# Order of GpSimd's transfer requests in the modulation phase of a one-core decoder layer

## Chip, cores and metric

The kernel runs on one core of one Trainium2 chip. The metric is device time in microseconds (us) of one execution. The profile is of one further execution of the same program; its times are us from the start of its span.

## What is computed

The reference is one hybrid decoder layer (gated linear attention and retention heads side by side, then a mixture of experts), each half modulated by a condition vector `c`. Cut to what matters here:

```python
mod = jax.nn.silu(c) @ w_ada[l] + b_ada[l]
sh1, sc1, g1, sh2, sc2, g2 = jnp.split(mod[:, None, :], 6, axis=-1)
h = rmsnorm(x, norm1[l]) * (1.0 + sc1) + sh1
x = x + g1 * hybrid_mixer(h, positions, w_in[l], ...)
h = rmsnorm(x, norm2[l]) * (1.0 + sc2) + sh2
x = x + g2 * moe_ffn(h, ...)
return rmsnorm(x, norm_f)
```

`x` is 2048 rows of 1024 floats, `w_ada` is 1024 x 6144, `w_in` 1024 x 3600.

## The kernel before

The program is a row of phases, each a block in which the five engines run their own lists of instructions and meet at the end: modulation, projection, mixer, routing, experts, finish. Between two blocks all engines pass a barrier, which none passes before every engine is through with its own list, final waits included; then the block's semaphores are cleared and the next block begins.

**The modulation phase** (`phase_modulation`, its heading lines up to L291) computes the first four of twelve 512-column chunks of `mod`, that is `sh1` and `sc1`, which the projection needs. Chunk n of `w_ada` is 1024 x 512 floats. It is loaded in two halves, `w_in[n][0]` and `w_in[n][1]` (these are the semaphores that count their arrival), of 1 MiB each.

- **SP** asks for `c`, for the constants, and then for the eight halves of `w_ada` in order, with no wait between them (L220 to L225).
- **ScalarE** computes exp(-c), and asks for the biases and `norm1` (L231, L232).
- **VectorE** makes silu(c), spreads it over 128 columns, and for each finished chunk adds the bias out of PSUM (L270) and, for chunks 2 and 3, forms the scale `A1` (L273). Its list ends with a wait for the second of these.
- **TensorE** multiplies (L289): eight products of 128x512 for each chunk, four for each half, every product shown as two instructions. It waits for a half before the half's first product.
- **GpSimd** fills two tiles (L237, L238: a tile of ones for a later phase, and a tile `mod_zero` of zeros). Then it asks for transfers that are for others: the first two tiles of `x` (512 KiB each) and the first two chunks of the projection's weights `w_in` (2 MiB each, tile `early_w_raw`), so that these are in place when the projection begins, and three stores of `mod_zero` into DRAM, to the spare last 128 rows of the tables `h2` and `y` (512 KiB and twice 256 KiB), which routing and the experts use much later. Before these requests stand waits for arrivals of `w_ada` halves, which set when each goes out. Its list ends with a wait for the three stores (`zero_out`, 48).

SP's transfers go over the queue q1, ScalarE's over q10, GpSimd's over q0. All run on the same 16 DMA engines.

**The projection phase** (`phase_projection`) starts with ScalarE's sums of squares of the two `x` tiles (L405), then normalisation on VectorE (L471 to L475), TensorE's transposes (L539), and the splits of the first weight chunk (L401, L466). It waits for both `x` tiles and the first weight chunk at once, for the second weight chunk only after the third row tile. Its SP, ScalarE, VectorE, TensorE and GpSimd lists are not touched. GpSimd's first instruction there is a fill of `pro_rank` (L333).

Of the kernel before, what the change touches and what calls it, by code (L numbers as in the profile page):

```python
# [31 lines left out]
N = 512  # L32
# [28 lines left out]
def w_in_column(chunk):  # L61

    return chunk * N + (RANK if chunk * N >= GLR else 0)
# [76 lines left out]
def tiles_of(ap):  # L140

    return ap.rearrange("o (t p) d -> p (o t) d", p=P)


def rows_of(ap):

    return ap.rearrange("o (s p) n -> p (o s) n", p=P)


def row(ap, n=P):  # L150

    return ap.rearrange("o n -> (o n)").partition_broadcast(n)
# [40 lines left out]
def phase_modulation(nc, k, A, keep):  # L193


    FIRST = 4
    HK = KD // 2
    c_row, neg, den, silu_row = (k.sb(n, [KD, P]) for n in ("c_row", "exp_neg_c", "den", "silu_row"))
    silu = keep["silu"]
    silu_rep = k.sb("silu_rep", [P, KD, P])  # L200
    w = k.sb("w_ada", [P, FIRST, KD, N])
    b = k.sb("b_ada", [P, 2 * D])
    scale = k.sb("scale", [P, D])
    norm1 = k.sb("norm1", [P, D])
    zero = k.sb("zero", [P, D])
    acc = k.ps("acc", [P, 2, N])
    turned = k.ps("turned", [P, N])
    c_in, b_in, const_in, exp_done, dve_step, row_ready, row_turned = k.sems(
        "c_in b_in const_in exp_done dve_step row_ready row_turned")
    silu_ready, acc_full, acc_read, scale_ready = k.sems("silu_ready acc_full acc_read scale_ready")  # L210
    zero_set, zero_out = k.sems("zero_set zero_out")
    w_in = [[k.sem(f"w_in{n}{half}") for half in range(2)] for n in range(FIRST)]
    w_dram = rows_of(A["w_ada"])
    ones, ident = keep["const"]("ones"), keep["const"]("ident")

    with nc.Block() as block:

        @block.sync
        def _(sp):
            sp.dma_start(c_row[:], A["c"].rearrange("o (s p) -> (o s) p", p=P)).then_inc(c_in, 16)  # L220
            sp.dma_start(keep["const_all"][:], A["const"][:, 0:CONST_SHARED]).then_inc(const_in, 16)
            for n in range(FIRST):
                for half in range(2):
                    rows = slice(half * HK, (half + 1) * HK)
                    sp.dma_start(w[:, n, rows], w_dram[:, rows, n * N:(n + 1) * N]).then_inc(w_in[n][half], 16)  # L225

        @block.scalar
        def _(act):
            act.wait_ge(c_in, 16)
            nc.scalar.activation(neg[:], c_row[:], ACT.Exp, scale=-1.0).then_inc(exp_done, 1)  # L230
            act.dma_start(b[:], row(A["b_ada"][:, 0:2 * D])).then_inc(b_in, 16)  # L231
            act.dma_start(norm1[:], row(A["norm1"])).then_inc(b_in, 16)  # L232

        @block.gpsimd
        def _(pool):

            nc.gpsimd.memset(keep["glr_t"][:], 1.0).then_inc(zero_set, 1)  # L237
            nc.gpsimd.memset(zero[:], 0.0).then_inc(zero_set, 1)  # L238

            pool.wait_ge(w_in[1][1], 16)  # L240
            for i in range(2):
                pool.dma_start(keep["x"][:, i], tiles_of(A["x"])[:, i:i + 1]).then_inc(keep["x_in"][i], 16)
            for c in range(2):
                pool.wait_ge(w_in[c + 2][0], 16)
                col = w_in_column(c)
                pool.dma_start(keep["w_raw"][:, c], rows_of(A["w_in"])[:, :, col:col + N]).then_inc(keep["raw_in"][c], 16)

            pool.wait_ge(zero_set, 2)
            pool.dma_start(keep["h2"][S:ROWS, :], zero[:]).then_inc(zero_out, 16)
            for half in range(2):  # L250
                pool.dma_start(keep["y"][half][S:ROWS, :], zero[:, 0:N]).then_inc(zero_out, 16)
            pool.wait_ge(zero_out, 48)

        @block.vector
        def _(dve):
            step = Steps(dve, dve_step)
            dve.wait_ge(exp_done, 1)
            step(nc.vector.tensor_scalar(den[:], neg[:], 1.0, None, ALU.add))
            step(nc.vector.reciprocal(neg[:], den[:]))
            nc.vector.tensor_tensor(silu_row[:], c_row[:], neg[:], ALU.mult).then_inc(row_ready, 1)  # L260
            dve.wait_ge(row_turned, 1)
            step(nc.vector.tensor_copy(silu[:], turned[:, 0:KD]))
            for s in range(KD):
                nc.vector.tensor_scalar(silu_rep[:, s], ones, silu[:, s:s + 1], None, ALU.mult).then_inc(silu_ready, 1)
            dve.wait_ge(b_in, 32)
            for n in range(FIRST):
                dve.wait_ge(acc_full, n + 1)
                cols = slice((n % 2) * N, (n % 2 + 1) * N)
                out = keep["sh1"] if n < 2 else scale
                nc.vector.tensor_tensor(out[:, cols], acc[:, n % 2], b[:, n * N:(n + 1) * N], ALU.add).then_inc(acc_read, 1)  # L270
                if n >= 2:
                    dve.wait_ge(acc_read, n + 1)
                    nc.vector.scalar_tensor_tensor(out=keep["A1"][:, cols], in0=scale[:, cols], scalar=1.0,  # L273
                                                   in1=norm1[:, cols], op0=ALU.add, op1=ALU.mult).then_inc(scale_ready, 1)
            dve.wait_ge(scale_ready, 2)

        @block.tensor
        def _(pe):
            pe.wait_ge(const_in, 16)
            pe.wait_ge(row_ready, 1)  # L280
            nc.tensor.transpose(turned[:, 0:KD], silu_row[:], ident[0:KD, 0:KD]).then_inc(row_turned, 1)
            pe.wait_ge(silu_ready, KD)
            for n in range(FIRST):
                if n >= 2:
                    pe.wait_ge(acc_read, n - 1)
                for s in range(KD):
                    if s % HK == 0:
                        pe.wait_ge(w_in[n][s // HK], 16)
                    mm = nc.tensor.matmul(acc[:, n % 2], silu_rep[:, s], w[:, n, s], start=(s == 0), stop=(s == KD - 1))  # L289
                mm.then_inc(acc_full, 1)  # L290
# [1780 lines left out]
```

## Time and profile before

| | us |
|---|---|
| median of 3 runs | 4440.29 |
| lowest, highest | 4439.41, 4441.91 |
| the profiled execution | 4445.28 |
| its span, first to last instruction | 4443.7 |
| TensorE busy | 3998.1 |
| VectorE busy | 2431.6 |
| ScalarE busy | 1573.4 |
| GpSimd busy | 749.7 |

The span is the time from the first to the last instruction. The 1.6 us between it and the execution's own time lie around it. Busy time of an engine leaves out waits and requests for transfers, but GpSimd's row counts its requests. The times of the phases that matter here: the modulation phase is from 0 to the first instructions after the barrier at 47.7 us; the projection's first transposes are at 55.0 us.

### The profile page before, as it was taken

Reading aid. Unit: us, or ns where it says so; the run is one execution under the profiler, and the core shown is the slowest. Engines: PE = TensorE matmul, PEld = TensorE weight load, DVE = VectorE, ACT = ScalarE, POOL = GpSimd, SP = SyncE. Lnnn points to the kernel's source line nnn. Section 1 sums busy time; section 2 is a strip of 40 time slices with the busy share of each in tenths; the row PEclk is TensorE's granted clock in tenths of the full one; section 3 lists DMA queues with packets and bytes.
Section 4 is the critical chain, followed back from the end, with each engine's and each line's share of the span. In section 5 each row is a group of like instructions: output and inputs, shape, how many; then the busy total and the mean of one; then the engine's idle time right before and its main releaser. Section 6 shows DMA issues by size and latency. Waiting matters only on the chain. (4 is left out here: it accounts for less than half of the span.)

```text
span 4443.7 us, 64529 instructions
## 1 busy us (share of the span) xinstructions
PE 3998.1 (90%) x18375; PEld 3255.1 (73%) x18376; DVE 2431.6 (55%) x3422; ACT 1573.4 (35%) x2327; POOL 749.7 (17%) x728
## 2 busy tenths in 40 slices
PE   6998997666699499999999999999999999999994
PEld 4886885555576387787888778887888878888873
DVE  4122221999566547546457656658656565544653
ACT  2213221555322135424235434435434344322432
POOL 1010010555122211012011111111111111110101
PEclk8999998777799699999999999999999999999997
DMA  6342343232322358647358758759756566643735
GB/s 225 113 164 78 131 151 122 87 116 90 117 95 108 128 150 269 210 138 240 112 146 270 237 165 262 221 161 326 230 168 218 170 231 201 210 119 109 234 133 175
DMA packets 339975, 758.60 MB, mean 171 GB/s; under 512 B 30443, under 2 KB 30741, under 8 KB 335301
## 3 DMA queue, kind: packets, MB, share of 16 engines
q1 hardware_dynamic: 279492, 587.17, 38.6%
q0 software_dynamic: 57680, 160.07, 13.5%
q10 hardware_dynamic: 2736, 10.49, 0.6%
q8 instruction: 41, 0.67, 0.1%
q14 instruction: 26, 0.21, 0.0%
HBM read 649.54 MB, written 108.07 MB: 170 GB/s over the span
## 5 line engine op out<-in xcount | busy, mean ns | idle before, releaser
L1664 ACT CAST exp_w_hi<-exp_w_raw 128x1024 fp32r<-128x1024 f32 x840 | 860.7, 1051 | 949.3 <-PE exp_bank_acc L114 834.5
L1757 DVE TENSOR_TENSOR exp_w_lo<-exp_w_raw,exp_w_hi 128x1024 fp32r<-128x1024 f32 x840 | 978.0, 1217 | 64.5 <-ACT exp_w_hi L1664 59.6
L112 PE MATMUL exp_bank_acc<-exp_w_hi,exp_x_hi 128*128 128x512 f32 x2528 | 999.8, 395 | 15.0 <-DVE exp_w_lo L1757 12.9
L114 PE MATMUL exp_bank_acc<-exp_w_hi,exp_x_lo 128*128 128x512 f32 x2528 | 988.6, 391 | 0.0
L113 PE MATMUL exp_bank_acc<-exp_w_lo,exp_x_hi 128*128 128x512 f32 x2528 | 987.7, 391 | 0.0
L112 PEld LDWEIGHTS exp_bank_acc<-exp_w_hi,exp_x_hi 128*128 128x128 f32 x2528 | 477.0, 189 | 117.3 <-issue 15.8
L1646 POOL DMA_INDIRECT y_rows<-exp_act_row,exp_token x123 | 195.6, 1590 | 2147.1 <-DVE exp_act_row L1827 2100.5
L114 PEld LDWEIGHTS exp_bank_acc<-exp_w_hi,exp_x_lo 128*128 128x128 f32 x2528 | 476.5, 188 | 101.3
L113 PEld LDWEIGHTS exp_bank_acc<-exp_w_lo,exp_x_hi 128*128 128x128 f32 x2528 | 477.2, 189 | 95.7
L112 PE MATMUL exp_bank_acc<-exp_w_hi,exp_a_hi 128*128 128x512 f32 x1264 | 508.0, 402 | 15.0 <-DVE exp_a_lo L1815 9.1
L114 PE MATMUL exp_bank_acc<-exp_w_hi,exp_a_lo 128*128 128x512 f32 x1264 | 494.4, 391 | 0.0
L113 PE MATMUL exp_bank_acc<-exp_w_lo,exp_a_hi 128*128 128x512 f32 x1264 | 493.8, 391 | 0.0
L112 PE MATMUL pro_bank_acc<-pro_w_hi,pro_h_hi 128*128 128x512 f32 x896 | 356.1, 397 | 0.0
L114 PE MATMUL pro_bank_acc<-pro_w_hi,pro_h_lo 128*128 128x512 f32 x896 | 351.0, 392 | 0.0
L113 PE MATMUL pro_bank_acc<-pro_w_lo,pro_h_hi 128*128 128x512 f32 x896 | 350.9, 392 | 0.0
L112 PEld LDWEIGHTS exp_bank_acc<-exp_w_hi,exp_a_hi 128*128 128x128 f32 x1264 | 238.2, 188 | 75.5 <-DVE exp_a_lo L1815 22.0
L1791 DVE SCALAR_TENSOR_TENSOR exp_gate_up<-exp_bank_acc,exp_bias 128x512 f32<-128x512 f32 x158 | 108.9, 689 | 320.4 <-PE exp_bank_acc L114 320.0
L114 PEld LDWEIGHTS exp_bank_acc<-exp_w_hi,exp_a_lo 128*128 128x128 f32 x1264 | 238.0, 188 | 51.3
L1827 DVE SCALAR_TENSOR_TENSOR exp_act_row<-exp_bank_acc,exp_share,exp_g 128x512 f32<-128x512 f32 x123 | 92.0, 748 | 331.1 <-PE exp_bank_acc L114 322.7
L113 PEld LDWEIGHTS exp_bank_acc<-exp_w_lo,exp_a_hi 128*128 128x128 f32 x1264 | 238.7, 189 | 45.2
L1780 DVE TENSOR_TENSOR exp_gate_up<-exp_bank_acc,exp_bias 128x512 f32<-128x512 f32 x158 | 108.4, 686 | 263.8 <-PE exp_bank_acc L114 117.3
L1688 ACT CAST exp_a_hi<-exp_bank_ta 128x512 fp32r<-128x512 f32 x158 | 92.4, 585 | 452.7 <-PE exp_bank_ta L1884 452.7
(304 smaller groups left out, 4645.9 us busy)
## 6 DMA issues: line engine op xcount, KB each, us to landing
exp_w_raw<-in_w_gu SPq DMA_DIRECT2D x560, 512.0 KB, 7.5
exp_w_raw<-in_w_down SPq DMA_DIRECT2D x280, 512.0 KB, 6.0
exp_bias<-in_b_gu SPq DMA_DIRECT2D x35, 1024.0 KB
early_w_raw<-in_w_in POOLq DMA_DIRECT2D x14, 2048.0 KB, 10.6
proj<-pro_stage SPq DMA_DIRECT2D x112, 256.0 KB, 2.1
pro_w_ada<-in_w_ada POOLq DMA_DIRECT2D x64, 256.0 KB, 3.4
mix_proj<-proj SPq DMA_DIRECT2D x16, 768.0 KB, 4.4
mod_w_ada<-in_w_ada SPq DMA_DIRECT2D x8, 1024.0 KB, 16.3
```

The costliest lines, as they stand in the source:

```text
L112: nc.tensor.matmul(out, act_hi, w_hi, start=first, stop=False)
L113: nc.tensor.matmul(out, act_hi, w_lo, start=False, stop=False)
L114: return nc.tensor.matmul(out, act_lo, w_hi, start=False, stop=last)
L1646: pool.indirect_dma_start(out=keep["y"][c - NGU], out_offset=bass.IndirectOffsetOnAxis(ap=token[:, t:t + 1], axis=0), in_=weighted_at(c, t ...
L1664: nc.scalar.copy(whi[:, c % 2, j * SK:(j + 1) * SK], raw[:, n % RAW]).then_inc(hi_done, 1)
L1688: nc.scalar.copy(ahi[:, t, 4 * q:4 * q + 4], ta[:]).then_inc(ahi_done, 1)
L1757: nc.vector.tensor_tensor(wlo[:, c % 2, rows], raw[:, n % RAW], whi[:, c % 2, rows], ALU.subtract).then_inc(lo_done, 1)
L1780: nc.vector.tensor_tensor(gu[:, t % 2], acc[:, bank(c, t)], bias[:, column(c):column(c) + N], ALU.add).then_inc(read_done, 1)
L1791: nc.vector.scalar_tensor_tensor(out=gu[:, u], in0=acc[:, bank(c, t)], scalar=1.0, in1=bias[:, column(c):column(c) + N], op0=ALU.add, op1= ...
L1827: nc.vector.scalar_tensor_tensor(out=weighted_at(c, t), in0=acc[:, bank(c, t)], scalar=share[:, t:t + 1], in1=g2[:, cols], op0=ALU.mult, o ...
```

## The change

GpSimd's stores of zeros are asked for directly after the fills. Then the first `x` tile is asked for after the arrival of `w_in[0][0]`, the second after `w_in[0][1]`, the first projection weight chunk after `w_in[1][0]` and the second after `w_in[2][0]`. Before, both `x` tiles followed `w_in[1][1]`, the weight chunks followed `w_in[2][0]` and `w_in[3][0]`, and the stores of zeros came last. Nothing else is edited.

```diff
--- before.py
+++ after.py
@@ -237,18 +237,18 @@
             nc.gpsimd.memset(keep["glr_t"][:], 1.0).then_inc(zero_set, 1)
             nc.gpsimd.memset(zero[:], 0.0).then_inc(zero_set, 1)
 
-            pool.wait_ge(w_in[1][1], 16)
-            for i in range(2):
-                pool.dma_start(keep["x"][:, i], tiles_of(A["x"])[:, i:i + 1]).then_inc(keep["x_in"][i], 16)
-            for c in range(2):
-                pool.wait_ge(w_in[c + 2][0], 16)
-                col = w_in_column(c)
-                pool.dma_start(keep["w_raw"][:, c], rows_of(A["w_in"])[:, :, col:col + N]).then_inc(keep["raw_in"][c], 16)
-
             pool.wait_ge(zero_set, 2)
             pool.dma_start(keep["h2"][S:ROWS, :], zero[:]).then_inc(zero_out, 16)
             for half in range(2):
                 pool.dma_start(keep["y"][half][S:ROWS, :], zero[:, 0:N]).then_inc(zero_out, 16)
+            for i in range(2):
+                pool.wait_ge(w_in[0][i], 16)
+                pool.dma_start(keep["x"][:, i], tiles_of(A["x"])[:, i:i + 1]).then_inc(keep["x_in"][i], 16)
+            for c in range(2):
+                pool.wait_ge(w_in[c + 1][0], 16)
+                col = w_in_column(c)
+                pool.dma_start(keep["w_raw"][:, c], rows_of(A["w_in"])[:, :, col:col + N]).then_inc(keep["raw_in"][c], 16)
+
             pool.wait_ge(zero_out, 48)
 
         @block.vector
```

GpSimd's list in the modulation phase, before. In the brackets are the semaphores waited for: `mod_w_in11` is `w_in[1][1]`, the second half of chunk 1.

```order
L237 MEMSET mixing_glr_t 33x2048
L238 MEMSET mod_zero 128x1024
L242 DMA early_x<-in_x 128x1024 [waits mod_w_in11]
L242 DMA early_x<-in_x 128x1024
L246 DMA early_w_raw<-in_w_in 128x8x512 [waits mod_w_in20]
L246 DMA early_w_raw<-in_w_in 128x8x512 [waits mod_w_in30]
L249 DMA h2_rows<-mod_zero 128x1024 [waits mod_zero_set]
L251 DMA y_rows0<-mod_zero 128x512
L251 DMA y_rows1<-mod_zero 128x512
L216 UNCONDITIONAL_BRANCH [waits mod_zero_out]
```

The same place with the change:

```order
L237 MEMSET mixing_glr_t 33x2048
L238 MEMSET mod_zero 128x1024
L241 DMA h2_rows<-mod_zero 128x1024 [waits mod_zero_set]
L243 DMA y_rows0<-mod_zero 128x512
L243 DMA y_rows1<-mod_zero 128x512
L246 DMA early_x<-in_x 128x1024 [waits mod_w_in00]
L246 DMA early_x<-in_x 128x1024 [waits mod_w_in01]
L250 DMA early_w_raw<-in_w_in 128x8x512 [waits mod_w_in10]
L250 DMA early_w_raw<-in_w_in 128x8x512 [waits mod_w_in20]
L216 UNCONDITIONAL_BRANCH [waits mod_zero_out]
```

The three stores are now at the head, each of the four loads has a wait of its own, one to three halves of `w_ada` earlier than before, and the block's end still waits for the stores (`mod_zero_out`). The lists of TensorE, VectorE, ScalarE and SP are the same in both programs.

## Rows read from the trace of the kernel before

**Rows 1.** The page, its first line.
```profile
span 4443.7 us, 64529 instructions
```

**Rows 2.** Windows: us, busy us (instructions) by engine, clock, DMA share, GB/s.
```profile
core 0: us, PE busy (x) PEld busy (x) DVE busy (x) ACT busy (x) POOL busy (x), PEclk, DMA share, GB/s
0.00:47.70 47.70, 30.86 (x65) 13.04 (x66) 8.21 (x19) 1.61 (x3) 7.57 (x15) 0.98 0.92 347
42.00:45.40 3.40, 0.00 (x0) 0.00 (x0) 1.38 (x2) 0.00 (x0) 0.00 (x0) 1.00 0.99 393
45.40:47.70 2.30, 0.00 (x0) 0.00 (x0) 0.00 (x0) 0.00 (x0) 0.01 (x1) 0.50 0.01 2
58.00:58.50 0.50, 0.00 (x0) 0.00 (x0) 0.50 (x1) 0.03 (x1) 0.00 (x0) 0.50 0.10 33
95.00:100.00 5.00, 5.00 (x17) 4.23 (x16) 4.41 (x7) 1.07 (x2) 2.31 (x3) 0.50 0.35 116
```

**Rows 3.** DMA from 0 to 47.7 us: packets, MB, share by queue; then issues, us to landing.
```profile
DMA packets 6321, 16.57 MB, mean 347 GB/s; under 512 B 297, under 2 KB 305, under 8 KB 6193
...
q1 hardware_dynamic: 4384, 8.71, 49.6%
q0 software_dynamic: 1648, 6.29, 34.1%
q10 hardware_dynamic: 288, 1.57, 8.8%
...
early_w_raw<-in_w_in POOLq DMA_DIRECT2D x2, 2048.0 KB, 11.9
...
y_rows<-mod_zero POOLq DMA_DIRECT2D x2, 256.0 KB, 10.1
```

**Rows 4.** Timeline from 9 to 60 us: start, length, what, idle before.
```profile
13.39 0.34 PEld L289 LDWEIGHTS mod_bank_acc<-mod_w_ada,mod_silu_rep 128*128 128x128 f32 x1 [0.52 <-issue]
14.24 0.34 PEld L289 LDWEIGHTS mod_bank_acc<-mod_w_ada,mod_silu_rep 128*128 128x128 f32 x1 [0.52 <-issue]
...
19.71 1.21 POOL L242 DMA_DIRECT2D early_x<-in_x  x2 [16.11 <-DMA mod_w_ada<-in_w_ada]
...
33.78 3.67 PE L289 MATMUL mod_bank_acc<-mod_w_ada,mod_silu_rep 128*128 128x512 f32 x8 [0.69 <-DMA mod_w_ada<-in_w_ada]
...
33.93 0.89 POOL L246 DMA_DIRECT2D early_w_raw<-in_w_in  x1 [10.61 <-DMA mod_w_ada<-in_w_ada]
...
35.37 1.09 POOL L251 DMA_DIRECT2D y_rows<-mod_zero  x2
...
38.27 3.70 PE L289 MATMUL mod_bank_acc<-mod_w_ada,mod_silu_rep 128*128 128x512 f32 x8 [0.81 <-DMA mod_w_ada<-in_w_ada]
...
42.73 0.69 DVE L273 SCALAR_TENSOR_TENSOR early_A<-mod_scale,mod_norm 128x512 f32<-128x512 f32 x1
47.69 0.95 POOL L333 MEMSET pro_rank<- 128x1024 f32 x1 [11.23 <-POOLq L88]
...
57.22 0.54 POOL L349 DMA_DIRECT2D early_x<-in_x  x1 [8.58 <-PE pro_bank_tp L539]
```

**Rows 5.** DMA from 28 to 33 us, by queue.
```profile
q0 software_dynamic: 320, 1.31, 68.2%
q1 hardware_dynamic: 321, 0.63, 34.9%
```

**Rows 6.** DMA from 23 to 23.5 us, all packets and SP's.
```profile
DMA packets 95, 0.19 MB, mean 389 GB/s; under 512 B 0, under 2 KB 0, under 8 KB 95
...
q1 hardware_dynamic: 95, 0.19, 105.1%
```

**Rows 7.** DMA from 23.5 to 24 us, GpSimd's queue.
```profile
q0 software_dynamic: 18, 0.07, 38.2%
```

**Rows 8.** DMA from 37.5 to 38 us, SP's queue.
```profile
q1 hardware_dynamic: 6, 0.00, 2.6%
```

**Rows 9.** DMA from 45.5 to 46 us, GpSimd's queue.
```profile
q0 software_dynamic: 1, 0.00, 0.1%
```

## Prediction

> **What bounds the kernel now.** The change touches one list of one engine in the first 1% of the time: the modulation phase, 47.7 us of a span of 4443.7 us [rows 1, 2]. After it every phase runs the same instructions, so the first question is by how much the barrier at the end of this phase moves, and the second is whether a shift is carried to the end unchanged. I read, in this order, the windows, for what is busy; the DMA queues of that stretch, for how many bytes there are and how the queues share the engines; and the timeline, for who reaches the barrier last.
>
> The windows show that from 0 to 47.7 us the DMA engines are busy 0.92 of the time at a mean of 347 GB/s, while TensorE, the busiest engine, is busy 30.86 us and GpSimd 7.57 us [rows 2]. The queues carry 16.57 MB: 8.71 on SP's q1 (8.39 of `w_ada` in eight halves of 1.05, and the constants), 6.29 on GpSimd's q0 (1.05 of `x`, 4.19 of projection weights, 1.05 of zeros), 1.57 on ScalarE's q10 [rows 3]. While the engines are full they move about 390 GB/s: 393 in the window from 42.0 to 45.4 us, where the clock column also shows 1.00 and after which both stop [rows 2]; a single packet is left behind 45.5 us [rows 9]. So the phase is bound by its bytes, and what its end waits for depends on whose bytes come last.
>
> Before, the timeline says: the last half of `w_ada` has its last packets just behind 37.5 us [rows 8], TensorE starts on it at 38.27 and is through 3.70 us later, at 41.97, and VectorE's last instruction ends at 42.73 + 0.69 = 43.42 us [rows 4]. GpSimd asked for the last store of zeros at about 35.9 (the second of the two from 35.37 on [rows 4]), which landed 10.1 us later, at 46.0 [rows 3]. GpSimd is the last at the barrier, 2.6 us behind VectorE, and its next instruction is at 47.69 [rows 4], 1.7 us after the landing.
>
> **What the change moves: the same bytes in another order.** It removes and adds no instruction. GpSimd's seven requests go out earlier on an engine that does nothing else, so their issue costs nothing; the cover is its wait for `w_ada`, which ended before at 19.71 us at the earliest [rows 4]. The 16.57 MB at 390 GB/s are 42.5 us, so before the change the DMA engines are full from about 3 to 45.4 us; earlier requests fill no hole worth counting, and the last byte of the phase still lands at about 45.4 us. Three rows say what a request does to the others:
>
> - Share: when q0 and q1 both have work, they send as many packets as each other, 320 and 321, but q0 moves 1.31 MB and q1 0.63, since q0's packets are of 4 KB and q1's of 2 KB [rows 5]. So with GpSimd's loads under way `w_ada` gets 0.63 / 5 = 0.13 MB/us, a third.
> - Start: GpSimd asks for `x` at 19.71 [rows 4]; from 23.0 to 23.5 all 95 packets are still SP's [rows 6], and its own appear behind 23.5 [rows 7]. I take 3.9 us from request to first bytes with full DMA engines. With idle ones it is about 1 us: 57.22 [rows 4] to the window from 58.0 on [rows 2].
> - Arrival: from the last bytes behind 37.5 to TensorE's start at 38.27 is 0.7 us [rows 8, 4]; GpSimd sees a half 0.15 us after TensorE (33.93 against 33.78 [rows 4]), so 0.9 us.
>
> Now the new order, counted back from 45.4 us at 0.39 MB/us, since the sum of bytes is fixed. When `w_in[1][0]`, the third half, is in, what has landed is 0.31 + 1.57 + 3.15 of halves + 1.05 of zeros + 0.52 of the first `x` tile = 6.6 MB; 9.97 MB are left, 25.6 us, so this is at 19.8. The first weight chunk is asked for at 20.7 and flows from about 24.7. In between 1.95 MB land, 0.52 of them the second `x` tile, so 1.4 of the 2.1 MB up to `w_in[2][0]`; the other 0.67 at 0.13 MB/us take 5.2 us. `w_in[2][0]` is in at 30.0. The second weight chunk is asked for at 31 and flows from 35. By then the rest of the first chunk (0.76 MB) has taken 0.38 MB of `w_ada` along, and 2.1 us alone have given 0.82: of the last 3.15 MB of `w_ada` 1.95 are left. The second chunk's 2.10 MB take 1.05 along, so that 0.9 MB of `w_ada` are left when q0 is empty. **The last half of `w_ada` is now what lands last, at 45.4 us**, not at 37.5; `w_in[3][0]` is in at about 41.9.
>
> The rest is one chain from rows: TensorE starts at 45.4 + 0.7 = 46.1 (the half before it takes it from 42.6 to 46.1 at 3.7 us or a little less, so it doesn't hold it up), is through at 49.8, VectorE 1.45 us later at 51.25 (43.42 - 41.97), and the barrier 1.7 us later at 52.95. Against 47.69 that is **5.3 us later**: 2.6 us less for the wait for zeros, and 7.9 us more for `w_ada`. GpSimd's final wait for zeros costs nothing now: they land in the first third of the phase.
>
> Is the shift carried on? The projection starts with both `x` tiles and the first weight chunk in place before and now, and waits for the second weight chunk only much later; nothing of what GpSimd asks for earlier is waited for at the start. So I add 5.3 us to everything. Against the profiled execution, 4445.28 us, the sum is 4450.6; against the median of the runs shown, 4440.29, it is **4445.6**. A measurement of this kernel can tell about 0.2%, 8.9 us, from no change, so the forecast is no change that can be told, with the truth on the slow side of it.
>
> Bounds. If the queues shared by bytes, `w_ada`'s 1.95 MB left at 35.0 would need 3.9 MB of traffic, 10 us, up to 45.0: 0.4 us less. If a request flowed after 1 us even with full engines, `w_in[3][0]` would come 1.05 MB before the end, at 42.7; TensorE would work on it from 43.4 to 47.1 and end 1.0 us later: +6.3. The 1.7 us of the barrier were seen with GpSimd last, not VectorE; from nothing to 2.6 us would give +3.6 to +6.2. Together +3.2 to +7.2.
>
> The Trainium skill has a figure on the start: DMA: Bandwidth & Descriptors, Specifications, gives about 1 us to the first byte of a GpSimd request. With idle engines the trace agrees (about 1 us), with full ones it shows 3.9. By the page's figure the sum, an estimate, would be 4446.6 rather than 4445.6.
>
> **Rivals.**
>
> - *The zeros' tail goes and `w_ada` keeps its pace.* Then VectorE sets the end as before at 43.4, the barrier opens at 45.1, and the time is 4440.3 - 2.6 = 4437.7. For it: GpSimd is the last by 2.6 us. Against it: rows 5 show `w_ada` at a third of the bandwidth, and the change puts 6.29 MB beside it instead of 3.15 (`x` and the first weight chunk). Chance 0.06. The Trainium skill states a rule that points this way (the same page, Rules for kernel authors: issue a transfer early, wait for it late, so that its fixed cost overlaps), and in the same table one that points the other (transfers asked for by different engines interleave on the same 16 DMA engines). Nothing above hangs on either.
> - *A smaller shift.* If the second weight chunk flows so late that under 1.05 MB of `w_ada` are left then (a start of over 6 us instead of 3.9), or if another part of the projection start gains, `w_ada` is not last, or only just. The shift is then between -1 and +3: about 4441. Chance 0.10.
> - *TensorE falls to its half clock in the new gaps: slower.* With `w_ada` at a third of the bandwidth TensorE waits 2 to 4 us before `w_in[2][0]` and `w_in[3][0]`. After it stood still from 41.97 us the granted clock was still 1.00 in the window to 45.4 and 0.50 behind [rows 2, 4], and the gap before `w_in[3][0]` would be as long, 3 to 4 us. At 0.50, the 1.2 GHz level, the weight loads come 0.85 us apart (13.39, 14.24 [rows 4]), so the eight instructions of a half take 6.8 us instead of 3.7. At the half clock for `w_in[3][0]`, and for as much again as the 5 us of the window from 95 to 100 [rows 2], the two halves would end at 42.6 + 6.8 + 3.7 to 6.8 = 53.1 to 56.2, 3.3 to 6.4 us later: +8.6 to +11.7, that is 4449 to 4452. It decides only if the fall comes before the sixth half is done and lasts into the seventh. Chance 0.09.
> - The likeliest case keeps 0.75.
>
> That the change doesn't do what it says can be left out: the lists show each wait and request where the edit puts it.
>
> **How the numbers follow.** The predicted time is that of the likeliest case, 4445.6. Its own range is +3.2 to +7.2 (4443.5 to 4447.5), and the point at which TensorE's clock moves in the projection can add or take 2 us, as 5 us at the half clock [rows 2] lose 2.5. The range reaches down into the second rival and up into the third: 4441.0 to 4450.0. Slower by over 0.2% needs 4449.2: most of the third rival, 0.08. Faster by over 0.2% would need 4431.4; the whole phase could not give it, since TensorE's own products would still end near 40 us: 0.01. Within 0.2%: 0.91.
>
> **What would show it right or wrong.** In the profile after: the phase's bytes still 16.57 MB and ending near 45.4 us; TensorE with gaps before `w_in[2][0]` and `w_in[3][0]`, starting its last eight products near 46 us instead of 38.27; VectorE's last instruction near 51 us; GpSimd's fill of `pro_rank` near 53 us instead of 47.69. The forecast is wrong if `w_ada`'s last packets come before 40 us, if the DMA engines show holes, or if the fill moves by 5 us but the end of the span by another amount.

## The result, and the profile after

The changed kernel takes 4445.97 us (median of 22 runs, 4442.61 to 4452.31) against 4439.67 us for the kernel before in the same series (22 runs, 4433.6 to 4443.9): 6.3 us more, ratio 1.0017 with a 95% interval of 1.0011 to 1.0024. The forecast was 4445.6, or +5.3 us, in a range of 4441.0 to 4450.0. The interval lies wholly above 1, so the slowdown, small as it is, is real; with 22 runs of each kernel less than the 0.2% that the prediction named can be told.

The profiled execution of the changed kernel has a span of 4443.1 us, 0.6 us shorter than that of before. Single executions vary by several us, so the end of one span tells nothing; the place of the change has to be read from landmarks close behind it. The timeline of the changed kernel, from 9 to 60 us (start, length, instruction, idle time before it and what ended it), answers to [rows 4]:

```profile
9.64 0.54 POOL L246 DMA_DIRECT2D early_x<-in_x  x1 [3.98 <-DMA mod_w_ada<-in_w_ada]
...
18.19 0.54 POOL L246 DMA_DIRECT2D early_x<-in_x  x1 [8.02 <-DMA mod_w_ada<-in_w_ada]
...
20.90 0.92 POOL L250 DMA_DIRECT2D early_w_raw<-in_w_in  x1 [2.17 <-DMA mod_w_ada<-in_w_ada]
...
30.50 3.67 PE L289 MATMUL mod_bank_acc<-mod_w_ada,mod_silu_rep 128*128 128x512 f32 x8 [1.99 <-DMA mod_w_ada<-in_w_ada]
30.65 0.89 POOL L250 DMA_DIRECT2D early_w_raw<-in_w_in  x1 [8.83 <-DMA mod_w_ada<-in_w_ada]
...
35.51 3.70 PE L289 MATMUL mod_bank_acc<-mod_w_ada,mod_silu_rep 128*128 128x512 f32 x8 [1.33 <-DMA mod_w_ada<-in_w_ada]
...
43.48 8.80 PE L289 MATMUL mod_bank_acc<-mod_w_ada,mod_silu_rep 128*128 128x512 f32 x16 [4.28 <-DMA mod_w_ada<-in_w_ada]
...
53.05 0.69 DVE L273 SCALAR_TENSOR_TENSOR early_A<-mod_scale,mod_norm 128x512 f32<-128x512 f32 x1
54.80 0.95 POOL L333 MEMSET pro_rank<- 128x1024 f32 x1 [23.25 <-POOLq L88]
```

GpSimd's requests go out at 9.64, 18.19, 20.90 and 30.65 us. TensorE's last sixteen instructions on `w_ada` start at 43.48; before, the last sixteen were two groups of eight at 33.78 and 38.27. VectorE ends at 53.74 instead of 43.42, and the fill of `pro_rank`, the first instruction behind the barrier, is at 54.80 instead of 47.69: **7.1 us later**.

The DMA view of the changed kernel from 0 to 55 us (packets, MB, share of the engines, by queue; last row an issue with its us to landing) answers to [rows 3]:

```profile
DMA packets 6320, 16.57 MB, mean 301 GB/s; under 512 B 296, under 2 KB 304, under 8 KB 6192
...
q1 hardware_dynamic: 4384, 8.71, 43.5%
q0 software_dynamic: 1648, 6.29, 29.4%
...
y_rows<-mod_zero POOLq DMA_DIRECT2D x2, 256.0 KB, 10.5
```

The bytes are the same, 16.57 MB, to the digit by queue. The zeros, asked for at about 4 to 5, land 10.5 us later, long before anything depends on them. From 36 to 40 us, with the second weight chunk beside the last of `w_ada`, the queues share as in [rows 5]:

```profile
q0 software_dynamic: 253, 1.04, 67.6%
q1 hardware_dynamic: 251, 0.51, 35.5%
```

253 packets against 251, 1.04 MB against 0.51. From 45 to 46 us the DMA view has SP's queue alone:

```profile
q1 hardware_dynamic: 116, 0.20, 56.2%
```

So the last byte still comes between 45 and 46 us, but now it is `w_ada`'s. The windows of the changed kernel (us, busy us of PE, PEld, DVE, ACT, POOL, then the granted clock) show one thing more:

```profile
39.30:43.40 4.10, 0.00 (x0) 0.00 (x0) 1.33 (x2) 0.00 (x0) 0.00 (x0) 1.00 1.03 386
44.00:47.00 3.00, 3.00 (x5) 1.21 (x4) 0.00 (x0) 0.00 (x0) 0.00 (x0) 0.50 0.54 199
47.50:52.00 4.50, 4.50 (x12) 1.80 (x10) 0.00 (x0) 0.00 (x0) 0.00 (x0) 1.00 0.00 0
54.80:132.13 77.33, 59.64 (x272) 49.47 (x272) 39.75 (x43) 33.46 (x53) 9.56 (x15) 0.87 0.41 147
132.13:752.65 620.52, 597.01 (x2624) 490.86 (x2624) 134.27 (x125) 127.43 (x163) 53.56 (x94) 0.98 0.34 116
```

TensorE stands still from 39.3 to 43.4, and right after it has restarted the granted clock is 0.50 (in the row from 44 to 47 us), later 1.00 again (from 47.5 on). The last two rows are the first part of the projection up to its first copy into `glr_t`, and from there to the mixer's first fill. The same two stages before:

```profile
47.69:125.59 77.90, 60.24 (x272) 49.93 (x272) 39.75 (x43) 33.46 (x54) 9.53 (x15) 0.84 0.41 146
125.59:747.17 621.58, 598.10 (x2624) 491.61 (x2624) 134.26 (x125) 127.43 (x163) 53.55 (x93) 0.98 0.33 116
```

The first is 0.6 us shorter with the change, the second 1.1 us shorter. Of the 7.1 us at the barrier 5.5 are left at the mixer's start. The table below shows that single executions differ by as much in this stretch.

### The profile page after: what moved, and what is told of

It is laid out like the page before. It is cut to its first block and busy times, and to the rows that moved or that the text cites. A ratio compares the mean times of both kernels' runs of the same rounds, so it can differ in the third digit from the quotient of the medians.

```text
span 4443.1 us, 64529 instructions
## 1 busy us (share of the span) xinstructions
PE 3989.9 (90%) x18375; PEld 3247.0 (73%) x18376; DVE 2430.4 (55%) x3422; ACT 1573.8 (35%) x2327; POOL 751.8 (17%) x728
```

## Experiments

Landmarks of all profiled executions, in us from the start of the span, taken from their timelines. "Barrier" is the fill of `pro_rank`, "mixer" the first fill of `gla_state`, "routing" that of `run`. Ratios are against the kernel before on the same chip, with 95% intervals.

| kernel | VectorE's end | barrier | mixer | routing | time, ratio |
|---|---|---|---|---|---|
| before | 43.42 | 47.69 | 747.17 | 1137.74 | |
| before, again | 43.26 | 47.58 | 747.72 | 1138.22 | single run |
| changed | 53.74 | 54.80 | 752.65 | 1143.71 | 1.0017 (1.0011 to 1.0024) |
| changed, again | 54.25 | 55.32 | 753.72 | 1144.61 | single run |
| zeros_only | 47.42 | 48.48 | 749.03 | 1140.38 | 0.9998 (0.9989 to 1.0007) |
| loads_only | 51.01 | 52.08 | 752.67 | 1143.51 | 1.0014 (1.0005 to 1.0023) |
| filled_gap | 51.79 | 52.86 | 750.86 | 1141.87 | 1.0012 (1.0002 to 1.0021) |
| loads_late | 41.03 | 48.34 | 747.34 | 1140.52 | 1.0002 (0.9993 to 1.0011) |
| second_chunk_next | 41.29 | 42.66 | 741.01 | 1131.43 | 0.9985 (0.9976 to 0.9994) |
| second_chunk_next_early | 41.00 | 42.06 | 742.32 | 1135.60 | 0.9988 (0.9979 to 0.9997) |

From the barrier to the mixer's start the ten executions take 697.9 to 700.6 us. The two longest, zeros_only and loads_only, run the same projection as the changed kernel, which takes 697.9 and 698.4. So landmarks behind the barrier carry a scatter of 2 to 3 us of their own, and small differences there can't be put down to an edit; the timed runs have to decide.

**Both kernels once more.** No edit.

> The kernel before, once more, for the spread of its landmarks. Theory (bytes bind the modulation phase): the phase's last packets at 45.4 us again and GpSimd's fill of pro_rank (the first instruction behind the barrier) at 47.7, the mixer's first fill 747 us. Rival (the 7.1 us between the two profiles at the barrier are chance): the fill moves by several us from one execution to the next.

> The changed kernel once more. Theory (the gap before the seventh half always lets TensorE's clock fall): products of the last two halves take about 8.8 us again, fill of pro_rank at 54 to 55. Rival (the fall is chance): 7.4 us for the sixteen and the fill near 53.

The barrier of before stands within 0.1 us. That of the changed kernel is at 55.32, and its timeline shows why it isn't at 54.80:

```profile
43.21 9.59 PE L289 MATMUL mod_bank_acc<-mod_w_ada,mod_silu_rep 128*128 128x512 f32 x16 [4.15 <-DMA mod_w_ada<-in_w_ada]
...
53.56 0.69 DVE L273 SCALAR_TENSOR_TENSOR early_A<-mod_scale,mod_norm 128x512 f32<-128x512 f32 x1
55.32 0.95 POOL L333 MEMSET pro_rank<- 128x1024 f32 x1 [23.93 <-POOLq L88]
```

The last sixteen instructions took 9.59 us instead of 8.80, since the clock was at 0.50 from 41.4 to 48.2: here it fell while TensorE still stood, and it came back 1.1 us later than in the first profile (43.7 to 47.1). So the fall in this gap came both times, and its length varies. With the means of the two executions of each kernel, 55.06 against 47.64, the change costs 7.4 us at the barrier, 5.7 at the mixer's start, 6.2 at routing. The 6.3 us of the timed runs fit these.

**Zeros alone.** GpSimd's list starts with the three stores, then come the waits and loads of before.

```diff
+            pool.wait_ge(zero_set, 2)
+            pool.dma_start(keep["h2"][S:ROWS, :], zero[:]).then_inc(zero_out, 16)
+            for half in range(2):
+                pool.dma_start(keep["y"][half][S:ROWS, :], zero[:, 0:N]).then_inc(zero_out, 16)
             pool.wait_ge(w_in[1][1], 16)
...
-            pool.wait_ge(zero_set, 2)
-            pool.dma_start(keep["h2"][S:ROWS, :], zero[:]).then_inc(zero_out, 16)
...
```

> Only the stores of zeros go to the head; x and the projection weights keep the gates of before. Theory (w_ada is pushed back by what runs beside it, at a third of the bandwidth): zeros push w_ada back by their 1.05 MB, 2.7 us, so its last packets at about 40.1, TensorE's last eight products from 40.8 to 44.5, VectorE's last end at 45.9, fill of pro_rank at 47.0: -0.7 us, time unchanged. Rival (the stores at the head are what costs): the fill at 52 or later. Rival (the zeros' tail is simply gone): the fill at 44.5, 3.2 us earlier.

Its timeline:

```profile
37.19 8.78 PE L289 MATMUL mod_bank_acc<-mod_w_ada,mod_silu_rep 128*128 128x512 f32 x16 [2.83 <-DMA mod_w_ada<-in_w_ada]
...
46.73 0.69 DVE L273 SCALAR_TENSOR_TENSOR early_A<-mod_scale,mod_norm 128x512 f32<-128x512 f32 x1
48.48 0.95 POOL L333 MEMSET pro_rank<- 128x1024 f32 x1 [10.25 <-POOLq L88]
```

The barrier is 0.8 us later than before and the time unchanged within the interval. The two effects of the move cancel nearly. TensorE's start on the seventh half goes from 33.78 to 37.19, 3.4 us, and VectorE's end from 43.42 to 47.42, 4.0 us. But GpSimd no longer comes last, so the barrier is 1.06 us behind VectorE instead of 4.27, which gives 3.2 us back. The expectation, 47.0, was 1.5 us short, because the sixteen instructions took 8.78 us with the first part at the half clock (0.50 from 37.2 to 40.5 us), behind a gap of 2.83 us. It also could not have been reached: GpSimd's last packet comes just behind 46.0 us here, and by what loads_late shows below the fill cannot come before about 47.6 then.

**Loads alone.** The gates of the four loads as in the change, the stores of zeros last as before.

```diff
-            pool.wait_ge(w_in[1][1], 16)
             for i in range(2):
+                pool.wait_ge(w_in[0][i], 16)
...
             for c in range(2):
-                pool.wait_ge(w_in[c + 2][0], 16)
+                pool.wait_ge(w_in[c + 1][0], 16)
```

> Only the gates of the four loads are moved, as in the change; the stores of zeros stay last. Theory: w_ada is last with its packets, near 45.4, the seventh half's arrival about 40 to 42; TensorE's last product 50 to 52 (later if its clock falls in the gap), fill of pro_rank at 52 to 55: all of the loss is here, +5 to +6 us in time. Rival (the stores at the head are what costs): the fill within 1 us of 47.7.

```profile
27.87 0.89 POOL L246 DMA_DIRECT2D early_w_raw<-in_w_in  x1 [8.84 <-DMA mod_w_ada<-in_w_ada]
...
40.59 8.97 PE L289 MATMUL mod_bank_acc<-mod_w_ada,mod_silu_rep 128*128 128x512 f32 x16 [4.18 <-DMA mod_w_ada<-in_w_ada]
...
50.32 0.69 DVE L273 SCALAR_TENSOR_TENSOR early_A<-mod_scale,mod_norm 128x512 f32<-128x512 f32 x1
52.08 0.95 POOL L333 MEMSET pro_rank<- 128x1024 f32 x1 [21.68 <-POOLq L88]
```

Barrier 4.4 us later, time 1.0014: most of the loss is here, and the rival that the stores cost it is out. The seventh half reaches TensorE at 40.59 instead of 33.78, pushed back by the weight chunk that was asked for at 27.87 instead of 33.93. Against the mean of the two executions of before, 47.64, the two parts give +0.8 and +4.4, together about 5.3, where both at once give +7.2 and +7.7. The difference is no added delay of `w_ada`: VectorE's end moves by 4.1 in the one, 7.7 in the other and 10.4 to 10.9 with both, less than the 11.8 of the sum. It is the 3.2 us that the barrier gains once GpSimd is no longer the last. Each part gets them for itself, the two together get them only once.

**The clock after the gap.** The changed kernel with four products more on TensorE before the last chunk, into a bank that is no longer read; this adds work and takes none away.

```diff
             for n in range(FIRST):
+                if n == 3:
+                    for s in range(HK):
+                        nc.tensor.matmul(turned[:], silu_rep[:, s], w[:, 2, s], start=(s == 0), stop=(s == HK - 1))
                 if n >= 2:
```

> The changed kernel with four products more (eight instructions, 3.4 us) on TensorE in front of the last chunk, into a bank that nobody reads any more, so the engine stands still for under 1 us there. Theory (1.4 to 1.7 us of the shift at the barrier are the half clock of 1.2 GHz after the gap of 4.3 us): granted clock 1.00 throughout from 18 to 50 us, the sixteen instructions of the last two halves in about 7.4 us instead of 8.8, fill of pro_rank at 53.1 to 53.4 instead of 54.8. Rival (the clock has no part in it, the last arrival alone sets the end): the fill stays at 54.8.

Its timeline, and its window from 44 to 47 us:

```profile
39.06 3.60 PE L286 MATMUL mod_bank_turned<-mod_w_ada,mod_silu_rep 128*128 128x512 f32 x8
...
43.24 7.10 PE L292 MATMUL mod_bank_acc<-mod_w_ada,mod_silu_rep 128*128 128x512 f32 x16 [0.58 <-DMA mod_w_ada<-in_w_ada]
...
51.10 0.69 DVE L273 SCALAR_TENSOR_TENSOR early_A<-mod_scale,mod_norm 128x512 f32<-128x512 f32 x1
52.86 0.95 POOL L336 MEMSET pro_rank<- 128x1024 f32 x1 [21.11 <-POOLq L88]
```

```profile
44.00:47.00 3.00, 3.00 (x8) 1.33 (x7) 0.00 (x0) 0.00 (x0) 0.00 (x0) 1.00 0.51 189
```

The added work fills the engine to 42.66. The half arrives at 43.24, 0.24 us earlier than in the changed kernel's first profile and 0.03 later than in its second, the clock stays at 1.00, the sixteen take 7.10 us, and the barrier is at 52.86, 1.9 us and 2.5 us earlier than in these two. The sixteen instructions themselves took 8.80 and 9.59 there. So the half clock costs 1.7 and 2.5 us of the 7.1 and 7.7, the rest of the 1.9 being the earlier arrival; the rival is out. The timed runs have the median at +3.4 us (4443.77 against 4440.4) where the changed kernel has +6.3, in the right direction, but the two intervals overlap.

**The loads late.** The opposite of the change: `w_ada` gets the DMA engines, and what the projection needs comes after it.

```diff
+            pool.wait_ge(zero_set, 2)
             pool.wait_ge(w_in[1][1], 16)
+            pool.dma_start(keep["h2"][S:ROWS, :], zero[:]).then_inc(zero_out, 16)
...
+            pool.wait_ge(w_in[3][0], 16)
             for i in range(2):
...
+            pool.wait_ge(w_in[3][1], 16)
             for c in range(2):
-                pool.wait_ge(w_in[c + 2][0], 16)
```

> The other way round: zeros are asked for after w_in[1][1], both x tiles after w_in[3][0], both weight chunks after w_in[3][1], so w_ada has the engines nearly to itself. Theory: last packets of w_ada at about 32, TensorE never waits for it after the first half and ends near 40, VectorE 41.3, fill of pro_rank near 42.3, 5.4 us earlier than before; the first weight chunk lands at about 42.5, before ScalarE wants it 5.6 us behind the barrier; time -5 us, 4434 or 0.9988. Rival (the phase is bound by all its bytes, whatever the order): the fill not before 46. Rival (the projection's start then waits for the weights): the fill early, but the first transposes and the mixer's start no earlier than before.

```profile
8.89 30.69 PE L289 MATMUL mod_bank_acc<-mod_w_ada,mod_silu_rep 128*128 128x512 f32 x64 [3.55 <-DMA mod_w_ada<-in_w_ada]
...
33.32 1.80 POOL L251 DMA_DIRECT2D early_w_raw<-in_w_in  x2 [1.59 <-DMA mod_w_ada<-in_w_ada]
...
40.34 0.69 DVE L273 SCALAR_TENSOR_TENSOR early_A<-mod_scale,mod_norm 128x512 f32<-128x512 f32 x1
48.34 0.95 POOL L333 MEMSET pro_rank<- 128x1024 f32 x1 [13.21 <-POOLq L88]
```

TensorE works through from 8.89 to 39.58 with one run of 64 instructions, and VectorE is done at 41.03, as the theory had it. But the barrier is at 48.34, 7.3 us behind the last engine with work, and the time is that of before. No wait in any list names the weight chunks in this phase. The DMA view from 46.5 to 47 us has the last seven packets of GpSimd's second weight chunk:

```profile
q0 software_dynamic: 7, 0.00, 2.8%
```

The last of these is at 46.7, and the fill comes 1.6 us behind it. Here the theory fell: it took the barrier for a matter of the engines' lists alone. A new one was formed: the barrier doesn't open before all that GpSimd has asked for has landed.

The trace also shows which instruction holds it. Each engine's list ends, at the line of the block itself (L216), with one DRAIN. The view of that line in loads_late gives its length in ns and its start in us:

```profile
L216 ACTq DRAIN  x1: 150/150/150, 3.4 to 3.4; - x1
L216 SPq DRAIN  x1: 123/123/123, 19.2 to 19.2; - x1
...
L216 POOLq DRAIN  x1: 13609/13609/13609, 33.9 to 33.9; - x1
...
L216 DVEq DRAIN  x1: 10/10/10, 41.3 to 41.3; - x1
```

GpSimd's DRAIN, the `POOLq` row, starts right behind its last request, at 33.9, and ends 13.6 us later, at 47.5, which is 0.8 us behind its last packet. The fill follows 0.8 us after that. ScalarE's and SP's took 0.15 and 0.12 us, although ScalarE's transfers went on until 13.6 us and SP's until 32.6.

**The second weight chunk in the next phase.** As loads_late, with one load moved behind the barrier. The projection wants this chunk only after its third row tile.

```diff
-            for c in range(2):
+            for c in range(1):
...
+            col = w_in_column(1)
+            pool.dma_start(raw[:, 1], w_t[:, :, col:col + N]).then_inc(raw_in[1], 16)
+
             def load_w(half, c):
```

> As loads_late, but the second projection weight chunk is asked for by GpSimd at the start of the projection instead of in the modulation. Theory (the barrier does not open before everything that GpSimd asked for has landed, waited for by the program or not, 1.7 us behind the last packet): 2.1 MB or 5.4 us less, GpSimd's last packets near 41.3 and the fill of pro_rank near 43.0 instead of 48.3; the projection's start isn't held up by the later chunk, mixer start 5 us earlier than before, time 4433 to 4435. Rival (the barrier's 7.3 us behind VectorE's end had another cause): the fill at 47 or later.

Its timeline, and the mixer's first fill:

```profile
33.08 0.92 POOL L251 DMA_DIRECT2D early_w_raw<-in_w_in  x1 [1.59 <-DMA mod_w_ada<-in_w_ada]
...
40.60 0.69 DVE L273 SCALAR_TENSOR_TENSOR early_A<-mod_scale,mod_norm 128x512 f32<-128x512 f32 x1
42.66 0.95 POOL L333 MEMSET pro_rank<- 128x1024 f32 x1 [8.65 <-POOLq L88]
...
43.55 0.89 POOL L342 DMA_DIRECT2D early_w_raw<-in_w_in  x1
```

```profile
741.01 0.52 POOL L702 MEMSET mix_gla_state<- 128x512 f32 x1 [51.53 <-POOLq L88]
```

With that one load moved, the barrier goes from 48.34 to 42.66, 5.7 us earlier, while VectorE's end stays (41.03 and 41.29). GpSimd's DRAIN now lasts 8.6 us, from 33.2 to 41.8, again 0.8 us behind its last packet; it is still the last, by 0.3 us. The load's 2.1 MB are 5.4 us at 390 GB/s. The gain is kept: the mixer starts 6.4 us earlier than before (within the scatter of the table, the 5.0 of the barrier), and the time is 0.9985 of before, 4433.41 against 4440.4 us. **This version is faster than both kernels, by 7 us of 4440 against the one before.**

The second form asks for `x` after `w_in[2][1]` and for the first weight chunk after `w_in[3][0]`.

> As second_chunk_next, with x asked for after w_in[2][1] and the first weight chunk after w_in[3][0], one half earlier. Theory: fewer holes in the transfers, GpSimd's last packets near 40, w_ada's last near 36, TensorE through near 40.2, fill of pro_rank near 42 to 42.9, time the same as second_chunk_next or 1 us less. Rival (the earlier requests push the last half of w_ada behind TensorE's pace, as in the change): the fill later than in second_chunk_next.

```profile
31.03 0.92 POOL L251 DMA_DIRECT2D early_w_raw<-in_w_in  x1 [4.17 <-DMA mod_w_ada<-in_w_ada]
...
40.31 0.69 DVE L273 SCALAR_TENSOR_TENSOR early_A<-mod_scale,mod_norm 128x512 f32<-128x512 f32 x1
42.06 0.95 POOL L333 MEMSET pro_rank<- 128x1024 f32 x1 [10.11 <-POOLq L88]
```

The barrier is 0.6 us earlier still, now 1.06 us behind VectorE, which has become the last. GpSimd's DRAIN ends at 41.2 here. In time the two can't be told apart.

## Why the prediction held, and where it was off

- **The phase is bound by its bytes, and their order decides.** Shown: 16.57 MB in both, the last byte between 45 and 46 us in both, another queue's in each.
- **Sharing by packets, `w_ada` at a third.** Shown, in the rows from 36 to 40 us.
- **The walk through the requests.** Forecast 20.7, 31, and TensorE at 30.7 and 42.6 for the fifth and seventh half; measured 20.90, 30.65, 30.50 and 43.48. The 3.9 us from request to first bytes served well (x 3.9, the second weight chunk 4.4). Only the seventh half was 0.9 us off.
- **TensorE's last product at 49.8.** It came at 52.28. This is the step that failed inside a forecast that held. The sum let the arrival of the last half, at 46.1, set the end, with the seventh half just done by then. In the run the seventh half starts at 43.48, and at the full clock the two halves take 7.1 us from there (filled_gap), which makes the end 50.6 rather than 49.8; so it is the seventh half's arrival that sets the end. The half clock, which the sum left out, adds the other 1.7 us. The prediction had both pieces, the one as an upper bound (+6.3, the half at 43.4) and the other as a rival.
- **The clock rival** was given 0.09 and a price of 3.3 to 6.4 us. Its event came in both profiled executions of the changed kernel, so the chance was far too low; its price, measured at 1.7 and 2.5 us, was put too high, since the clock came back 3.6 and 5.0 us after TensorE's restart, and a half takes 6.8 at the half clock. The condition that the prediction gives for it counts the halves one too low: the two halves of its sum are the seventh and the eighth. In zeros_only it fell around a gap of 2.83 us too, shorter than the stand that the prediction compared with.
- **The barrier, 1.7 us.** With VectorE last it is 1.06 us, in five kernels here, 0.6 us less. The range had room for this.
- **Who holds the barrier before.** The prediction read the 46.0 us landing of the zeros as GpSimd's wait for them. The wait ends there, but loads_late shows that without it GpSimd's DRAIN would have held the barrier until its last transfer had landed. The sum came out the same because the zeros were both. The rival "the zeros' tail goes" had a price worked out on the same reading, 45.1. If `w_ada` had kept its pace, the phase's last bytes, near 45.4 us, would have been GpSimd's, and its DRAIN would have held the fill to about 47; this is reasoned from the runs, no run has this order.
- **Carried on one to one.** Of 7.4 us at the barrier (means of two) 5.7 are found at the mixer and 6.2 at routing. The projection up to the mixer is 1.7 us shorter in the changed kernel than in the one before, but loads_only and zeros_only, with the same projection, take 2.4 us longer than the changed kernel. So the loss on the way lies within the scatter of single executions, and no run shows that the change caused it.

In the first profile the error at the barrier adds up: +0.8 for the seventh half, +1.7 for the clock, -0.6 for the barrier, together about +1.8 us (+2.4 in the second). Against it stand -1.2 to -1.7 on the way, and the two nearly cancelled: 5.3 us forecast, 6.3 measured. That the time is closer to the forecast than its terms are is luck.

## What to carry to other kernels

When the transfer engines are full, as here, an earlier request gains nothing by itself: ask whose bytes it pushes back, and give the order of landing to what the longest chain of work waits for. Here a queue with packets of 4 KB took two thirds beside one with packets of 2 KB, so the prefetch left a third of the bandwidth to the stream that the engines waited for. And move across a phase's end what the next phase doesn't need at once; here moving one load of 2 MB did more than any of the orders within the phase that were run.

## What the runs showed of the hardware

- **The end of a phase waits for GpSimd's transfers, waited for or not.** What waits is the DRAIN at the end of GpSimd's list. In loads_late, second_chunk_next, second_chunk_next_early, zeros_only and the changed kernel it ends 0.7 to 0.8 us behind GpSimd's last packet, at 47.5, 41.8, 41.2, 46.8 and 44.1 us; in the kernel before, where the zeros have landed when it starts, it takes 0.6 us. SP's and ScalarE's DRAIN take 0.12 and 0.15 us in all ten executions, with their transfers still under way.
- **Around gaps of 2.83, 4.15, 4.18 and 4.28 us in TensorE's work the granted clock was 0.50, the 1.2 GHz level** (zeros_only, the changed kernel again, loads_only, the changed kernel), for 3.4 us (43.7 to 47.1) in one execution of the changed kernel and 6.8 us (41.4 to 48.2, 1.8 of them before TensorE's restart) in the other. Filling the gap with products that nobody needs bought 1.9 and 2.5 us at the barrier against these two.
- **A GpSimd request with full DMA engines took 2.6 to 4.4 us to its first packet** (19.71 to 23.7 before, 30.65 to 35.0 in the changed kernel, 37.33 to 39.9 in zeros_only), with idle ones 1.2 to 1.6 us (57.22 to 58.4 before, 43.55 to 45.1 in second_chunk_next). The Trainium skill (DMA: Bandwidth & Descriptors, Specifications) has about 1 us for this, which the traces come near to only with idle engines.
